# One transfer split in two and the norm weights loaded first, in an encoder layer on eight cores

### Which function is being tuned?

```python
def reference(x, p, norm_mix, w_in, ...):
    h = x
    for i in range(DEPTH):                       # DEPTH = 1
        hn = rms_norm(h, norm_mix[i])
        proj = hn @ w_in[i]
        gq, gk, gv, glr, gog, aq, ak, av = jnp.split(proj, SPLIT_POINTS, axis=-1)
        o_gla = gla_group(gq, gk, gv, glr, ...)
        o_att = band_attention(aq, ak, av, rel_bias[i])
        h = h + jnp.concatenate([o_gla, o_att], axis=-1) @ w_out[i]
        h = h + peer_ffn(rms_norm(h, norm_ffn[i]), peer_wq[i], peer_subkeys[i], peer_u[i], peer_v[i])
        gate = jax.nn.sigmoid(rms_norm(h, norm_ple[i]) @ w_ple_gate[i])
        h = h + (p[i] @ w_ple[i]) * gate
    return rms_norm(h, final_norm)
```

### Which lines change?

The norm weights (`gains_t`, 16 KB) are the first transfer instead of the second. The first block's transfer is split: its x columns (256 KB) come next and signal a new semaphore, its weight columns (384 KB) follow and signal the block's old one. ScalarE's first `XH` copy and GpSimd's first `XO` product wait for the new semaphore, the first `FH` copy for the old one. The other seven blocks stay as they were.

```diff
-    s_hi0, s_lo0 = sem("first_high"), sem("first_low")
+    s_x0, s_hi0, s_lo0 = sem("first_x_loaded"), sem("first_high"), sem("first_low")
...
-            for d in range(ND):
+            sp.dma_start(gain_t[:], ins["gains_t"]).then_inc(s_gain, 16)
+            sp.dma_start(F[:, 0, 0:SEQ], ins["first"][:, 0:SEQ]).then_inc(s_x0, 16)
+            sp.dma_start(F[:, 0, SEQ:FIRST_W], ins["first"][:, SEQ:FIRST_W]).then_inc(s_first[0], 16)
+            for d in range(1, ND):
                 sp.dma_start(F[:, d, :], ins["first"][:, d * FIRST_W:(d + 1) * FIRST_W]).then_inc(s_first[d], 16)
-                if d == 0:
-                    sp.dma_start(gain_t[:], ins["gains_t"]).then_inc(s_gain, 16)
...
             for d in range(ND):
-                pool.wait_ge(s_first[d], 16)
+                pool.wait_ge(s_first[d] if d else s_x0, 16)
                 nc.gpsimd.tensor_scalar(XO[:, d, :], XT[:, d, OWN:SEQ], gain_t[:, G_FFN + d:G_FFN + d + 1], None, ALU.mult)\
                     .then_inc(s_xo, 1)
...
             for d in range(ND):
+                act.wait_ge(s_first[d] if d else s_x0, 16)
+                A(XH[:, d, :], XT[:, d, :], ACT.Copy, scale=gain_t[:, G_MIX + d:G_MIX + d + 1]).then_inc(s_xh, 1)
                 act.wait_ge(s_first[d], 16)
-                A(XH[:, d, :], XT[:, d, :], ACT.Copy, scale=gain_t[:, G_MIX + d:G_MIX + d + 1]).then_inc(s_xh, 1)
                 A(FH[:, :, d, :], F[:, d, SEQ:FIRST_W].rearrange("p (u n) -> p u n", u=len(FIRST)), ACT.Copy).then_inc(s_hi0, 1)
```

### Where does the old version spend its time?

One profiled execution on the slowest core, in us unless ns is written; L12 is line 12 of the kernel. 1 busy time (PEld: TensorE's weight loads), 2 busy tenths in 40 slices (PEclk: granted clock), 3 DMA queues, 4 the chain that ended last, 5 costly groups with the idle time before them and its releaser, 6 DMA issues.

```text
span 371.8 us, 4564 instructions; the slowest of 8 cores (367.8 to 371.8 us)
## 1 busy us (share of the span) xinstructions
PE 307.2 (83%) x1568; PEld 212.6 (57%) x1568; DVE 248.5 (67%) x685; ACT 127.9 (34%) x243; POOL 98.4 (26%) x104
## 2 busy tenths in 40 slices
PE   4999999999899989997768895777974676666795
PEld 2888899998899988852223562223631222222284
DVE  0774189899557656666885548875778866886515
ACT  3684178636562724211030010322002213340163
POOL 3320009300000002433243323353233342234004
PEclk9899999999899999999698999899999999999997
DMA  7999716542999978999999999999999999999400
GB/s 185 306 355 326 241 47 226 150 193 73 297 314 329 361 290 301 294 324 346 345 342 322 344 343 346 340 325 341 340 340 329 334 345 347 343 339 299 194 0 30
DMA packets 17542, 104.52 MB, mean 281 GB/s; under 512 B 2416, under 2 KB 3568, under 8 KB 6384
## 3 DMA queue, kind: packets, MB, share of 16 engines
q0 software_dynamic: 9504, 67.11, 53.2%
q1 hardware_dynamic: 8016, 37.12, 30.3%
HBM read 103.96 MB, written 0.26 MB: 280 GB/s over the span
## 4 chain that ended last, share of the span: by engine, by line
PE 37%; DMA 29%; DVE 23%; ACT 5%; issue 4%; DVEq 0%; SPq 0%; ACTq 0%; POOLq 0%
DMA expert_row<-uv,expert 28%; PE bank L601 9%; DVE expert_row L1424 6%; PE bank L815 5%; PE bank L573 3%; PE bank L561 3%; PE bank L574 2%; PE bank L563 2%; PE bank L562 2%; DVE w_low L1099 2%; DVE diag L1429 2%; PE bank L767 2%; DMA gains_t<-gains_t 2%; DVE hit L1402 2%; PE bank L584 2%
## 5 line engine op out<-in xcount | busy, mean ns | idle before, releaser
L815 PE MATMUL bank<-expert_row,diag 128*128 128x512 f32 x256 | 128.8, 634 | 50.3 <-DVE diag L1429 49.3
L815 PEld LDWEIGHTS bank<-expert_row,diag 128*128 128x128 f32 x256 | 45.6, 196 | 124.8 <-issue 123.4
L522 POOL DMA_INDIRECT expert_row<-uv,expert x62 | 68.2, 1099 | 132.3 <-PE bank L815 113.8
L1424 DVE SCALAR_TENSOR_TENSOR expert_row<-expert_row,xf 128x1024 f32<-128x1024 f32 x64 | 78.2, 1222 | 29.7 <-DMA expert_row<-uv,expert 29.4
L1045 ACT ACTIVATE gelu<-acts 128x1 f32<-128x1 f32 x64 | 13.0, 203 | 152.7 <-DVE expert_row L1424 152.6
L1429 DVE TENSOR_SCALAR diag<-dup,gelu,gate 128x128 f32<-128x128 f32 x64 | 26.5, 415 | 26.7 <-ACT gelu L1045 26.3
L561 PE MATMUL bank<-w_high,xg_t_high 128*128 128x256 f32 x96 | 28.4, 295 | 2.1 <-DVE w_low L1099 2.1
L1099 DVE TENSOR_TENSOR w_low<-w_raw,w_high 128x2048 fp32r<-128x2048 f32 x11 | 25.4, 2319 | 6.3 <-ACT w_high L877 6.3
L562 PE MATMUL bank<-w_low,xg_t_high 128*128 128x256 f32 x96 | 27.8, 290 | 0.0
L563 PE MATMUL bank<-w_high,xg_t_low 128*128 128x256 f32 x96 | 27.8, 290 | 0.0
L877 ACT ACTIVATE w_high<-w_raw 128x2048 fp32r<-128x2048 f32 x11 | 20.8, 1907 | 6.7 <-DMA w_raw<-weights 4.2
(11 more groups left out here) (255 smaller groups left out, 542.0 us busy)
## 6 DMA issues: line engine op xcount, KB each, us to landing
w_raw<-weights SPq DMA_DIRECT2D x18, 1024.0 KB, 12.0
x_t_first_weights<-first SPq DMA_DIRECT2D x8, 640.0 KB, 12.6
x_rows<-x SPq DMA_DIRECT2D x4, 512.0 KB, 18.4
w_raw_mixed<-weights SPq DMA_DIRECT2D x2, 1024.0 KB, 6.4
w_ple<-w_ple SPq DMA_DIRECT2D x2, 512.0 KB, 5.8
keys_t<-keys_t SPq DMA_DIRECT2D x1, 1024.0 KB, 6.5
w_raw_row<-weights SPq DMA_DIRECT2D x1, 1024.0 KB, 15.2
w_raw_part<-weights SPq DMA_DIRECT2D x2, 512.0 KB, 12.6
```

What stands on the lines that cost most here:

```text
L522: nc.gpsimd.indirect_dma_start(row[j % RING][:], None, ins["uv"], bass.IndirectOffsetOnAxis(ap=expert[:, j:j + 1], axis=0)).then_inc(s_row ...
L815: last = mm(acc[half][:], diag[j % DIAGS][:], row[j % RING][:, D + half * SEQ:D + (half + 1) * SEQ], start=False, stop=(j == PAIRS - 1))
L1424: V_.scalar_tensor_tensor(out=u, in0=u, scalar=1.0, in1=XF[:], op0=ALU.mult, op1=ALU.mult, accum_out=acts[:, j:j + 1]).then_inc(s_dot, 1)
```

### How fast was the old version?

| what | value |
|---|---|
| time, median of 3 runs | 376.96 us (376.69 to 377.67) |
| profiled execution, its own time | 373.52 us |
| its span, slowest core (core 2) | 371.8 us |
| PE / DVE / ACT busy | 83% / 67% / 34% of the span |
| mean DMA rate | 281 GB/s |

### What did the forecast say?

The prediction took TensorE to bound the first stage, with only its start movable: 0.6 us from an earlier weights' copy plus a few tenths from the first pass; 376.96 less 0.8 gives 376.2 us, 8 times in 10 between 374.9 and 377.3.

### What happened to the run time?

Slower: a run takes 0.67% more time than it did.

| | before | changed |
|---|---|---|
| time, median of 6 runs each | 376.66 us | 380.5 us |
| ratio of changed to before | | 1.0067, 95% interval 1.004 to 1.0093 |
| profiled execution, its own time | 373.52 us | 377.69 us |
| its span, slowest core | 371.8 us | 376.0 us (core 6) |
| the same comparison, repeated later | 373.56 us | 375.17 us, ratio 1.0044 (1.0027 to 1.0062) |

The changed kernel is slower: by 2.5 us by the first ratio, by 1.6 us by the second. The two medians of the first comparison lie further apart than its ratio says, by 3.8 us or 1.0%.

A forecast was written before the change was run, and what follows sets the result against it.

The forecast's parts named there:

- the first stage is bound by TensorE once it has begun: First stage from 9.45 us: 144 matmuls stand in the chain as one unbroken stretch of 34.33 us.
- what moves its start on every core moves the end: Start of TensorE's first stretch: a microsecond gained at the front reaches the kernel's end nearly whole.
- The copy of x did leave the path: ScalarE's start: norm weights leave the path, and the copy of x falls into the wait for the weights.
- the bytes ahead of its weight half are the same as before plus 16 KB: First block's weight half: lands at 7.8 to 8.2 us on the slowest cores; weights' copy starts 0.6 us earlier.
- The few tenths that the sum added for a shorter first pass: TensorE's slow first pass, 2.93 us for six matmuls: an earlier start might spare a few tenths of a us.
- a gain of 0.6 us on core 2: Core 2's copy of the weights starts near 8.0 us instead of 8.57.
- do not all set the end: Cores whose norm weights lagged the block more gain more than 0.6 us, but not all of them determine the end.
- a way to lose: Weight half, issued 0.8 us later, shares engines with later blocks; TensorE starts at 9.9 us; no chance of its own.
- any loss over 0.3%: Whole kernel slower by more than 0.3%: chance 0.07, against 0.57 for within 0.3% and 0.36 for faster.

The follow-up runs named there:

- the two later comparisons: Unchanged kernel, timed beside two groups of follow-up runs: 373.47 us beside four of them, 373.56 us beside two on another chip.

### Why was the prediction wrong?

The forecast was 376.2 us and 0.2% faster; measured were 380.5 us and 0.67% slower (0.40 to 0.93), and 0.44% (0.27 to 0.62) slower when both were timed again. The main cause is the 16 KB of norm weights at the head of the queue: with them put first and nothing else changed, the kernel took 0.42% longer.

What held: the first stage is bound by TensorE once it has begun (144 products in one stretch of 33 to 36 us on every core, before and after), and what moves its start on every core moves the end. With the first copy of x done three times, a delay of 1.51 us that touches no transfer, the time rose by 1.2 us (0.5 to 1.8). The copy of x did leave the path: on core 2 it starts at 6.81 instead of 7.94 us.

**The step that failed: "the bytes ahead of its weight half are the same as before plus 16 KB, and that half is issued two instructions later ... I put its landing at 7.8 to 8.2 us".** The prediction reasoned that the weight half would land when the whole block had, or a few tenths later, because hardly more bytes were ahead of it. It counted bytes and issue time, and took the rate of the first microseconds as given. The rate was not the same with another transfer at the head of the queue. With the 16 KB of norm weights ahead, a core moved 397 KB from 2 to 5 us where it had moved 737. The copy of the weights started at 8.0 to 8.65 us on seven of the eight cores, and at 7.41 on the eighth, instead of 5.95 to 8.63. On the two cores with the latest start, for which the landing was forecast, it started at 8.48 and 8.43 us. Put first alone, with the block left whole and nothing else changed, the norm weights cost 0.42% (0.26 to 0.59), as much as the whole change when it was timed again. Split alone, with the norm weights behind, the block cost 0.07% (-0.06 to 0.21): the split shows no cost of its own, and no gain either. The few tenths that the sum added for a shorter first pass did not come: the first six products took 2.93 us or 2.92 on all eight cores of the changed kernel, where three cores of the kernel before had taken 1.65 to 2.69.

**The second fault: the sum was made for the slowest core alone.** The prediction worked out a gain of 0.6 us on core 2, the slowest, and said that other cores might gain more but "do not all set the end". On core 2 0.07 us came, and no core gained more than 0.19. Before, the cores of each pair of neighbours had started 0.7 to 2.6 us apart: first products at 7.03 and 8.62, 9.45 and 6.83, 8.32 and 8.98, 9.51 and 7.33 us. The change brought the quick ones to 8.3 to 9.55 us and the mean from 8.26 to 9.13 us, while the latest start hardly moved (9.51 to 9.55 us). Over all timed executions of the repetition, each one's quickest core ended 3.5 us later than before, the mean core 2.4 us and the slowest 1.6 us. Why the slowest ends later although the latest start in the traces did not move is not settled. Two explanations are possible: more cores near the latest make the slowest of eight later, since what follows the first product differs by 1.6 us and more from core to core in every trace, or the quick cores' lead had left bandwidth to the others. The lost lead alone does not seem to be enough: with the block split and the norm weights behind it the quickest core ended 1.5 us later, the slowest only 0.4 us, and the time stayed within the noise. Nor does the start cover the loss: in the repetition the mean start came 0.7 us later and the time rose by 1.6 us (1.0 to 2.3).

The prediction also wrote down a way to lose, the weight half landing at 9 us and a time of 377.4 us. It had the right direction and the right wait. It expected competition from the blocks behind, not a slower queue, and gave 0.07 to any loss over 0.3%. The extra 3 us of the first pair of profiles, in the stage of the gathered rows, cannot be laid to the change: in the later runs, where the kernel before took 373.5 us each time, the stage takes 192.8 us against 191.5, where the two first profiles have 195.1 against 192.0. The first profiles came from unlike executions: the profiled one of before took 373.52 us where its timed runs beside the changed kernel took 376.66. Whether the remaining 1.3 us belongs to the change stays open, as the later profile of the changed kernel is its longest execution.

What stays open is what holds back the large rows. On one core the queue ran slow for about 2.5 us from the start of the 128 short rows, and for about 1.5 us from that of 16 rows of 1 KB put there instead. In time the 16 rows of 1 KB cost 0.33% (0.12 to 0.55), which does not tell an issue slot of 0.44 us from the cost of the short rows.

### What carries over to other kernels?

A small transfer moved ahead of the first large one can cost far more than its own bytes: look at what the queue moves in the microseconds behind it. Here the norm weights were cheaper behind the first block, although ScalarE then waited for them on every core. Before summing on the slowest core of an eight-core kernel, look at the start on all of them, and at the spans of all timed executions. And a profile pair is compared only if both executions ran at their kernel's usual time in the same conditions.

### What did the hardware show that was not expected?

The first 640 KB of a core, at the head of the queue, landed 4.3 to 7.0 us after issue in one and the same execution of the kernel before (the shortest of each core's eight blocks), and quick and slow cores came in neighbouring pairs: from 2 to 5 us, cores 0 and 1 moved 841 and 606 KB, 2 and 3 660 and 851, 4 and 5 851 and 602, 6 and 7 662 and 820. The sums are alike (1,447 to 1,511 KB). Which core of a pair is the quick one is not fixed: run again, the unchanged kernel had 658 and 866 KB on cores 0 and 1, and 835 and 603 on 2 and 3.

The Trainium skill, HBM Reference, Specifications (TRN2), says that the two cores of a domain share its bandwidth. Sums that agree where their parts differ would fit such sharing, but no run here had one core of a pair idle, so it is not tested. With the norm weights ahead the sums fall to 741 to 825 KB in the changed kernel, about half of what the same pairs moved before in the same 3 us, so a limit of the pair at the rate of before is not what held them back then.

The kernel before took 373.5 us in the two later comparisons, on two chips, and 376.7 us in the first. That is 3.2 us apart, more than either ratio gives to the change (2.5 and 1.6 us), and nothing here shows why.
